# High and low activations side by side: five matmuls for six in a float32r encoder step

## The chip, the cores and the metric

One NeuronCore of one Trainium2 chip runs the whole program. The metric is device time in microseconds of one execution, as the median of several.

## The reference

One layer of a streaming encoder for 512 prompt frames and 32 sample frames, which share the weights. Cut to what matters (float32, D_MODEL 1024, D_FF 2816):

```python
def mixer(xn, conv_prev, w_in, ln_g, ln_b, w_s, b_s, conv_w, w_pa, w_pb, w_o):
    z = xn @ w_in                      # 1024 x 7168: u_a | v_a | B | C | h | gate_a | gate_b
    u_a, v_a, bg, cg, hh, ga, gb = jnp.split(z, SPLIT_IDX, axis=-1)
    u = jax.nn.gelu(u_a, approximate=False)
    v = layernorm(jax.nn.gelu(v_a, approximate=False), ln_g, ln_b)
    a = u * spatial_gate(v, w_s, b_s)  # per 128 positions: tril(w_s[g]) @ v + b_s[g]
    xc = jnp.concatenate([conv_prev, cg * hh], axis=1)
    conv = conv_w[0] * xc[:, :L] + conv_w[1] * xc[:, 1:L + 1] + conv_w[2] * xc[:, 2:]
    m = sigmoid(ga) * (a @ w_pa) + sigmoid(gb) * (bg * conv @ w_pb)
    return m @ w_o, xc[:, -2:], v

x = x + mixer(rmsnorm(x, norm_mix), ...)
x = x + (silu(xn2 @ w_gate) * (xn2 @ w_up)) @ w_down     # xn2 = rmsnorm(x, norm_ffn)
y = rmsnorm(x, norm_final)
```

## The kernel before

All activations lie features first: 128 features on the partitions, the N = 544 frames (512 + 32) on the free axis, in two halves of 272. A float32 product is made of three float32r products: weights and activations are each split in a high part (a cast to float32r) and a low part (what the cast left), and `act_hi x w_hi + act_lo x w_hi + act_hi x w_lo` is summed in PSUM (lines 423, 424 and 425).

The weights come in **units**: 1 MB, eight blocks (k) of 128 x 256 (two output tiles, i = 0 and 1), for the two down products 12 or 10 blocks of 128 x 128 (one output tile). There are two slots for raw, high and low weights. SyncE loads a unit, ScalarE makes the high part (`split_hi`, line 645; line 650 with the norm's gain in 8 operations, called the hi pass), VectorE the low part (`split_lo`, lines 848 and 854, the lo pass). Both engines do this in program order for the next unit, between their work on the tiles of this one.

TensorE makes one output tile after another: `product_half` for h = 0 and 1, each over all k, three matmuls of 272 columns for each k. Tiles go alternately to two **pairs** of PSUM banks of `ps_main` (one bank a half); a pair must be free (`pair_free`, semaphore `dve_out`) before its next tile. VectorE takes a tile out of PSUM in one operation that also does arithmetic (`take_times_r`, line 861, times the row norm r; line 1153 and others).

The phases, in order: v (4 units of v_a; gelu, then each tile is turned by TensorE to token order, `turn_v`, line 455, through `ps_t` and `ps_g` by turns, and `take_v` copies it); mix (4 rounds of 4 units: C, h, B, u_a; `convolve`, `times_b`, `mix_positions`, which multiplies v by w_s into `ps_g`, line 544, and `gate_u`); merge_a and merge_b; out; ffn_1, down_1, ffn_2, down_2 (the hidden layer in two parts). In the first round of mix VectorE also makes the layer norm's statistics (lines 922 to 950), the sample group's v rows (958, 960) and the bias (`add_bias`, line 966, from the position sums of w_s in `ps_t`). While the first unit of merge_a runs, GpSimd adds the high and low parts of x to the residual in one operation (line 1288). At the end each tile of the result is turned by TensorE (`turn_y`), ScalarE squares it (line 784), and the sums over features give the last norm (lines 630 and 631).

## Time and profile before

| | us |
|---|---|
| median of 3 runs | 944.7 (944.35 to 947.05) |
| the profiled run | 944.17 |
| its span | 942.4 |

| engine | busy us | share of the span |
|---|---|---|
| TensorE matmul (PE) | 922.2 | 98% |
| TensorE weight load (PEld) | 917.0 | 97% |
| VectorE (DVE) | 512.6 | 54% |
| ScalarE (ACT) | 259.4 | 28% |
| GpSimd (POOL) | 62.9 | 7% |

Matmuls overlap in the records: each of the 7008 records of lines 423 to 425 is about 290 ns long, but they start every 0.126 us. What a matmul costs is read from the distance between starts. The mean granted clock of TensorE over the span is 0.993 of full speed.

### The profile page before, as it was taken

The page shows a single profiled execution, that of the slowest core. Times are in us where ns is not written, and L with a number is a line of the kernel's source. Part 1 is how long each engine was busy: PE and PEld are TensorE (multiplying, and loading weights), DVE is VectorE, ACT ScalarE, POOL GpSimd, SP SyncE. Part 2 cuts the span into 40 slices and gives each one's busy share as a digit, 9 for nine tenths or more (in the row PEclk, how much of TensorE's full clock was granted, in tenths as well). Part 3 has the DMA queues.
Part 4 walks back from the last instruction along what each step waited for, and adds up shares of the span by engine and source line. Part 5 has one row for each costly group of instructions (what it writes and reads, how often), then busy time and mean ns, then how long its engine had stood idle before and what let it go on. Part 6 is the DMA issues. An engine that isn't in the chain of part 4 may idle for free.

```text
span 942.4 us, 17750 instructions
## 1 busy us (share of the span) xinstructions
PE 922.2 (98%) x7273; PEld 917.0 (97%) x7273; DVE 512.6 (54%) x923; ACT 259.4 (28%) x378; POOL 62.9 (7%) x64
## 2 busy tenths in 40 slices
PE   6999999999998999999999999999999999999995
PEld 6999999999998999999999999999999999999995
DVE  4567777666566333355578655555533355555452
ACT  7333332223233333222211211222212122112331
POOL 0000010000004000000024200000000000000330
PEclk8999999999999999999999999999999999999998
DMA  9221232221222222222222222222223422221312
GB/s 282 94 73 63 90 96 90 86 73 64 89 89 70 72 85 88 90 89 89 89 90 90 90 90 90 89 89 67 67 84 116 134 82 80 78 65 48 90 48 95
DMA packets 90230, 83.50 MB, mean 89 GB/s; under 512 B 1612, under 2 KB 88756, under 8 KB 90196
## 3 DMA queue, kind: packets, MB, share of 16 engines
q1 hardware_dynamic: 90196, 83.03, 28.0%
...
## 4 chain that ended last, share of the span: by engine, by line
PE 97%; DMA 1%; issue 0%; SPq 0%; DVE 0%; ACT 0%; ACTq 0%; DVEq 0%
PE ps_main L425 32%; PE ps_main L423 31%; PE ps_main L424 31%; DMA tok<-in_x_prompt_dram 1%; PE ps_g L544 1%; PE ps_g L455 0%; PE ps_t L455 0%; PE ps_g L545 0%; PE ps_g L464 0%; PE ps_t L529 0%; PE ps_t L448 0%; SPq L325 0%; PE ps_main L630 0%; ACT tok L808 0%; ACTq L109 0%
## 5 line engine op out<-in xcount | busy, mean ns | idle before, releaser
L423 PE MATMUL ps_main<-act_hi,w_hi 128*128 128x272 f32 x2336 | 676.5, 290 | 3.2 <-DVE sig L861 3.2
L425 PE MATMUL ps_main<-act_hi,w_lo 128*128 128x272 f32 x2336 | 677.5, 290 | 0.0
L424 PE MATMUL ps_main<-act_lo,w_hi 128*128 128x272 f32 x2336 | 672.8, 288 | 0.0
L423 PEld LDWEIGHTS ps_main<-act_hi,w_hi 128*128 128x128 f32 x2336 | 440.8, 189 | 4.3 <-DVE sig L861 3.4
L424 PEld LDWEIGHTS ps_main<-act_lo,w_hi 128*128 128x128 f32 x2336 | 441.4, 189 | 0.2 <-issue 0.2
L425 PEld LDWEIGHTS ps_main<-act_hi,w_lo 128*128 128x128 f32 x2336 | 440.1, 188 | 0.0
L645 ACT CAST w_hi<-w_raw 128x2048 fp32r<-128x2048 f32 x50 | 95.3, 1906 | 283.6 <-PE ps_main L425 283.5
L848 DVE TENSOR_TENSOR w_lo<-w_raw,w_hi 128x2048 fp32r<-128x2048 f32 x50 | 128.0, 2559 | 48.2 <-ACT w_hi L645 48.0
L650 ACT ACTIVATE w_hi<-w_raw,g_cols 128x256 fp32r<-128x256 f32 x224 | 92.5, 496 | 97.8 <-PE ps_main L425 97.4
L854 DVE SCALAR_TENSOR_TENSOR w_lo<-w_raw,g_cols,w_hi 128x256 fp32r<-128x256 f32 x224 | 91.4, 480 | 47.6 <-ACT w_hi L650 47.3
L1153 DVE TENSOR_TENSOR gate_sb<-ps_main,r_all 128x544 f32<-128x544 f32 x22 | 16.0, 725 | 73.6 <-PE ps_main L425 73.3
L755 ACT ACTIVATE gate_sb<-gate_sb 128x544 f32<-128x544 f32 x22 | 14.5, 659 | 109.4 <-DVE gate_sb L1153 109.4
L1316 POOL TENSOR_TENSOR y_sum<-y_sum,y_sq 128x544 f32<-128x544 f32 x7 | 18.8, 2686 | 376.1 <-ACT y_sq L784 376.1
L861 DVE TENSOR_TENSOR sig<-ps_main,r_x 128x544 f32<-128x544 f32 x16 | 11.5, 723 | 46.6 <-PE ps_main L425 46.6
L732 ACT ACTIVATE sig<-sig 128x544 f32<-128x544 f32 x16 | 10.5, 659 | 78.9 <-DVE sig L861 78.9
L1187 DVE TENSOR_TENSOR resid<-resid,ps_main 128x544 f32 x8 | 5.8, 721 | 39.5 <-PE ps_main L425 39.5
L1162 DVE TENSOR_TENSOR up_sb<-ps_main,r_all 128x272 f32<-128x272 f32 x44 | 19.2, 436 | 8.2 <-PE ps_main L425 8.2
L1206 DVE TENSOR_TENSOR x_last<-resid,ps_main 128x272 f32<-128x272 f32 x16 | 7.0, 436 | 29.4 <-PE ps_main L425 29.3
L1168 DVE TENSOR_TENSOR act_lo<-up_sb,act_hi 128x272 f32 x44 | 19.5, 443 | 5.5 <-DVE act_hi L1167 0.2
L1166 DVE TENSOR_TENSOR up_sb<-up_sb,gate_sb 128x272 f32<-128x272 f32 x44 | 19.5, 443 | 3.5
L1273 POOL COPY v_stage<-tok 128x512 f32 (+1 forms) x8 | 5.3, 661 | 220.1 <-PE ps_g L545 173.3
L1167 DVE CAST act_hi<-up_sb 128x272 f32 x44 | 13.3, 302 | 6.6 <-DVE up_sb L1166 3.5
...
## 6 DMA issues: line engine op xcount, KB each, us to landing
...
```

What stands on the lines that cost most here:

```text
L423: pe.matmul(out, whi, xhi, start=(k == 0), stop=False)
L424: pe.matmul(out, whi, xlo, start=False, stop=False)
L425: last = pe.matmul(out, wlo, xhi, start=False, stop=(k == blocks - 1))
L645: act.copy(w_hi[:, slot, :], w_raw[:, slot, :]).then_inc(hi_ready, 1)
L650: last = act.activation(w_hi[:, slot, at], w_raw[:, slot, at], ACT.Copy, scale=g1_cols[:, k:k + 1])
L848: dve.tensor_tensor(w_lo[:, slot, :], w_raw[:, slot, :], fbits(w_hi[:, slot, :]), ALU.subtract).then_inc(lo_ready, 1)
L854: last = dve.scalar_tensor_tensor(w_lo[:, slot, at], w_raw[:, slot, at], g1_cols[:, k:k + 1], fbits(w_hi[:, slot, at]), ALU.mult, ALU.subt ...
L1153: dve.tensor_tensor(halves(gate_sb[:, i, :]), ps_main[:, i, :, 0:HALF], halves(r_all[:]), ALU.mult).then_inc(dve_out[i], 2)
L1162: dve.tensor_tensor(x, psum_half(p, 1, i, h), r_all[:, cols], ALU.mult).then_inc(dve_out[i], 1)
L1166: link(dve.tensor_tensor(x, x, gate_sb[:, i, cols], ALU.mult))
L1168: dve.tensor_tensor(act_lo[:, block, cols], x, fbits(act_hi[:, block, cols]), ALU.subtract).then_inc(h_ready, 1)
L1316: pool.tensor_tensor(y_sum[:], y_sum[:], y_sq[:, slot, :], ALU.add).then_inc(ysum_done, 1)
```

## The change

- The high and the low part of the activations are one tile `feat`: for each block and half 272 high columns and behind them the 272 low columns of the same frames. The high weights then stream 1088 columns a block in three matmuls: for each half 364 (272 high and the first 92 low columns, into columns 0 to 363 of the half's bank), and one of 360 (the other 180 low columns of both halves) into a third bank. The low weights stream the high columns of each half, 272 and 272, as before, and add to the high sums. A block step is five matmuls, and the order is k outermost, both halves inside.
- The low sums now stand in PSUM columns of their own. ScalarE copies them to SBUF (`take_low`, two copies of 184 and 360 columns), VectorE adds them to the high sums (`take_sum`), and the operation that took the tile before follows from SBUF. `dve_out` counts these two.
- `ps_main` has three banks a pair; `ps_t` and `ps_g` become one `ps_m` of two banks. The turns, the turn of w_s, the position sums, the gate and the norm sums take turns in it, with new waits (`v_in_tok`, `bias_ready`, `y_in_tok`). The last turn of y uses `ps_main`.
- Work that was done by halves (merge_b, out, hidden, x_last) is done on 544 columns.
- The states are turned after merge_a and stored after the loads of merge_b.

```diff
-        act_hi, hi_at = sb("act_hi", [P, 3 * KD, N], F32R)
-        act_lo, lo_at = sb("act_lo", [P, 3 * KD, N], F32R)
+        feat, act_at = sb("feat", [P, 3 * KD, 2, N], F32R)
+        BLOCK = 8 * N
+        hi_at, lo_at = act_at + KD * BLOCK, act_at + KD * BLOCK + KD * BLOCK // 2
...
-        ps_main = ctx.enter_context(nc.psum_tensor("ps_main", [P, 2, 2, 512], F32))
-        ps_t = ctx.enter_context(nc.psum_tensor("ps_t", [P, 2, 512], F32))
-        ps_g = ctx.enter_context(nc.psum_tensor("ps_g", [P, 2, 512], F32))
-        ps_misc = [ps_t, ps_g]
-        ps_blocks = [t[:].rearrange("p b (m n) -> p (b m) n", n=P) for t in ps_misc]
-        first_pair = ps_main[:, 0, :, :].rearrange("p b (m n) -> p (b m) n", n=P)
-        x_blocks = [ps_blocks[0], ps_blocks[1], first_pair, ps_blocks[0], ps_blocks[1]]
+        ps_main = ctx.enter_context(nc.psum_tensor("ps_main", [P, 2, 3, 512], F32))
+        ps_m = ctx.enter_context(nc.psum_tensor("ps_m", [P, 2, 512], F32))
+        m_blocks = ps_m[:].rearrange("p b (m n) -> p (b m) n", n=P)
+        pair_blocks = [ps_main[:, i, 0:2, :].rearrange("p b (m n) -> p (b m) n", n=P) for i in range(2)]
+        x_blocks = [m_blocks, pair_blocks[1], pair_blocks[0], m_blocks, pair_blocks[1]]
+        cols_at = 2 * P
+        sums_at = 3 * P
 
...
-            def product_half(p, j, s, i, h, blocks, x0, width, ready=None):
-
-                pair = p.pair(s, i)
-                out = ps_main[:, pair, h, 0:HALF]
-                tok_h = slice(h * HALF, (h + 1) * HALF)
+            def weights(p, s, i, k):
+
+                at = k * 2 * P + i * P if p.per_unit == 2 else k * P
+                return w_hi[:, s % 2, at:at + P], w_lo[:, s % 2, at:at + P]
+
+            def high_by_half(p, s, i, h, k, x0):
+
+                whi, _ = weights(p, s, i, k)
+                pe.matmul(ps_main[:, p.pair(s, i), h, 0:HALF + LA], whi, feat[:, x0 + k, h, 0:HALF + LA],
+                          start=(k == 0), stop=False)
+
+            def high_by_rest(p, s, i, k, x0, blocks):
+
+                whi, _ = weights(p, s, i, k)
+                pe.matmul(ps_main[:, p.pair(s, i), 2, 0:2 * LC].rearrange("p (h n) -> p h n", h=2), whi,
+                          feat[:, x0 + k, :, HALF + LA:N], start=(k == 0), stop=(k == blocks - 1))
+
+            def low_by_half(p, s, i, h, k, x0, blocks):
+
+                _, wlo = weights(p, s, i, k)
+                return pe.matmul(ps_main[:, p.pair(s, i), h, 0:HALF], wlo, feat[:, x0 + k, h, 0:HALF],
+                                 start=False, stop=(k == blocks - 1))
+
+            def product(p, s, i, blocks, x0, ready=None, behind={}):
+
                 for k in range(blocks):
-                    if ready is not None:
-                        ready(k, h)
-                    at = k * width + (i * P if p.per_unit == 2 else 0)
-                    whi = w_hi[:, s % 2, at:at + P]
-                    wlo = w_lo[:, s % 2, at:at + P]
-                    xhi, xlo = act_hi[:, x0 + k, tok_h], act_lo[:, x0 + k, tok_h]
-                    pe.matmul(out, whi, xhi, start=(k == 0), stop=False)
-                    pe.matmul(out, whi, xlo, start=False, stop=False)
-                    last = pe.matmul(out, wlo, xhi, start=False, stop=(k == blocks - 1))
-                last.then_inc(tile_half, 1)
+                    for h in range(2):
+                        if ready is not None:
+                            ready(k, h)
+                        high_by_half(p, s, i, h, k, x0)
+                    high_by_rest(p, s, i, k, x0, blocks)
+                    for h in range(2):
+                        last = low_by_half(p, s, i, h, k, x0, blocks)
+                    if k == blocks - 1:
+                        last.then_inc(tile_half, 2)
+                    if (i, k) in behind:
+                        behind[i, k]()
...
             def turn_v(t):
 
                 pe.wait_ge(gelu_done, t + 1)
+                if t:
+                    pe.wait_ge(v_in_tok, t)
+                else:
+                    pe.wait_ge(rx_ready, 1)
                 if t == 1:
                     pe.wait_ge(cols_ready, 1)
                 if t == 2:
                     pe.wait_ge(ws_copied, 1)
-                if t > 2:
-                    pe.wait_ge(v_in_tok, t - 1)
...
+            def turn_ws():
+
+                pe.wait_ge(v_in_tok, 2)
+                pe.wait_ge(ws_loaded, 16)
+                for g in range(KD):
+                    last = pe.transpose(m_blocks[:, g, :], ws_in[:, g, :], ident[:, :])
+                last.then_inc(ws_turned, 1)
...
                 pe.wait_ge(ws_ready, 1)
-                pe.wait_ge(v_in_tok, KD - 1)
+                pe.wait_ge(v_in_tok, KD)
                 for b in range(2):
-                    last = pe.matmul(ps_t[:, b, :], ones[:, :], ws_t[:, b * KD // 2:(b + 1) * KD // 2, :].rearrange("p g i -> p (g i)"),
+                    last = pe.matmul(ps_m[:, b, :], ones[:, :], ws_t[:, b * KD // 2:(b + 1) * KD // 2, :].rearrange("p g i -> p (g i)"),
                                      start=True, stop=True)
...
@@ -540,24 +581,21 @@
 
                     if i == 1:
                         pe.wait_ge(gate_out, g)
+                    elif isinstance(j, int):
+                        pe.wait_ge(bias_ready, KD)
                     for c in range(CH):
-                        pe.matmul(ps_g[:, 0, c * P:(c + 1) * P], v_stage[:, c, :], ws_stage[:, :], start=True, stop=True)
-                    pe.matmul(ps_g[:, 1, 0:NS], v_stage[0:NS, CH, :], ws_stage[0:NS, 0:NS],
+                        pe.matmul(ps_m[:, 0, c * P:(c + 1) * P], v_stage[:, c, :], ws_stage[:, :], start=True, stop=True)
+                    pe.matmul(ps_m[:, 1, 0:NS], v_stage[0:NS, CH, :], ws_stage[0:NS, 0:NS],
...
-            def turn_y(j, s):
+            def turn_y(j, s, out=ps_m):
 
                 pe.wait_ge(dve_out[s], p.out_before(j, s) + 2)
-                turn_tokens(ps_misc[s], x_last[:, s, :]).then_inc(y_turned, 1)
+                wait(pe, y_in_tok, 2 * j + s)
+                turn_tokens(out, x_last[:, s, :]).then_inc(y_turned, 1)
+
+            def turn_last():
+
+                pe.wait_ge(dve_out[0], p.out_before(3, 0) + 2)
+                pe.wait_ge(dve_out[1], p.out_before(3, 1) + 2)
+                turn_tokens(ps_main[:, 0, :, :], x_last[:, 1, :]).then_inc(y_turned, 1)
...
+            def take_low(p, j, s, i, out):
+
+                pair = p.pair(s, i)
+                act.wait_ge(tile_half, 2 * p.tile(j, s, i) + 2)
+                x = halves(out)
+                act.copy(x[:, :, 0:LA], ps_main[:, pair, 0:2, HALF:HALF + LA])
+                act.copy(x[:, :, LA:HALF],
+                         ps_main[:, pair, 2, 0:2 * LC].rearrange("p (h n) -> p h n", h=2)).then_inc(low_ready, 1)
+
...
 
             def mix(j):
                 split_hi(p, j, 0, norm=True)
+                take_low(p, j, 0, 0, c_sb[:, 0, :])
                 if isinstance(j, int):
 
                     act.wait_ge(msq_done, 2)
                     act.activation(root[:], msq[:], ACT.Sqrt).then_inc(root_done, 1)
+                take_low(p, j, 0, 1, c_sb[:, 1, :])
                 split_hi(p, j, 1, norm=True)
+                wait(act, a_ready, 2 * j)
+                for i in range(2):
+                    take_low(p, j, 1, i, u_sb[:, i, :])
                 split_hi(p, j, 2, norm=True)
+                for i in range(2):
+                    take_low(p, j, 2, i, u_sb[:, i, :])
                 split_hi(p, j, 3, norm=True)
                 for i in range(2):
+                    take_low(p, j, 3, i, u_sb[:, i, :])
                     act.wait_ge(dve_out[i], p.out_before(j, 3, i) + 2)
...
-            def take_times_r(p, j, s, i, out, r):
-
-                done(p, j, s, i)
-                dve.tensor_tensor(halves(out), ps_main[:, i, :, 0:HALF], halves(r[:]),
-                                  ALU.mult).then_inc(dve_out[i], 2)
-
-            def psum_half(p, s, i, h, a=0, b=HALF):
-                return ps_main[:, p.pair(s, i), h, a:b]
-
-            def done(p, j, s, i, h=1):
-                dve.wait_ge(tile_half, 2 * p.tile(j, s, i) + h + 1)
-
+            def take_sum(p, j, s, i, out, low):
+
+                dve.wait_ge(low_ready, p.tile(j, s, i) + 1)
+                pair = p.pair(s, i)
+                dve.tensor_tensor(halves(out), ps_main[:, pair, 0:2, 0:HALF], halves(low),
+                                  ALU.add).then_inc(dve_out[pair], 1)
+                dve.wait_ge(dve_out[pair], p.out_before(j, s, i) + 1)
+
+            def take_times_r(p, j, s, i, out, r, low=None):
+
+                take_sum(p, j, s, i, out, out if low is None else low)
+                dve.tensor_tensor(out, out, r[:], ALU.mult).then_inc(dve_out[i], 1)
 
...
-            def split_block(x, block, signal):
-
-                link(dve.tensor_copy(act_hi[:, block, :], x))
-                dve.tensor_tensor(act_lo[:, block, :], x, fbits(act_hi[:, block, :]), ALU.subtract).then_inc(signal, 1)
+            def split_block(x, block, signal, per=1):
+
+                link(dve.tensor_copy(hi_of(block), halves(x)))
+                dve.tensor_tensor(lo_of(block), halves(x), fbits(hi_of(block)), ALU.subtract).then_inc(signal, per)
 
...
+                    wait(dve, a_ready, 2 * j)
+                take_sum(p, j, 1, i, prod[:], u_sb[:, i, :])
                 c = c_sb[:, i, :]
-                dve.tensor_tensor(xc[:, 2:2 + HALF], c[:, 0:HALF], psum_half(p, 1, i, 0), ALU.mult)
-                dve.tensor_tensor(xc[:, 2 + HALF:2 + NP], c[:, HALF:NP], psum_half(p, 1, i, 1, 0, H1P), ALU.mult)
-                dve.tensor_tensor(xc[:, NP + 4:N + 4], c[:, NP:N], psum_half(p, 1, i, 1, H1P),
-                                  ALU.mult).then_inc(dve_out[i], 2)
+                dve.tensor_tensor(xc[:, 2:2 + NP], c[:, 0:NP], prod[:, 0:NP], ALU.mult)
+                dve.tensor_tensor(xc[:, NP + 4:N + 4], c[:, NP:N], prod[:, NP:N],
+                                  ALU.mult).then_inc(dve_out[i], 1)
...
             def times_b(j, i):
                 if i:
                     dve.wait_ge(b_ready, 2 * j + i)
-                done(p, j, 2, i)
+                take_sum(p, j, 2, i, prod[:], u_sb[:, i, :])
                 y = conv[:, i, :]
-                dve.tensor_tensor(prod[:, 0:HALF], y[:, 0:HALF], psum_half(p, 2, i, 0), ALU.mult)
-                dve.tensor_tensor(prod[:, HALF:NP], y[:, HALF:NP], psum_half(p, 2, i, 1, 0, H1P), ALU.mult)
-                dve.tensor_tensor(prod[:, NP:N], y[:, NP + 2:CV], psum_half(p, 2, i, 1, H1P),
-                                  ALU.mult).then_inc(dve_out[i], 2)
+                dve.tensor_tensor(prod[:, 0:NP], prod[:, 0:NP], y[:, 0:NP], ALU.mult)
+                dve.tensor_tensor(prod[:, NP:N], prod[:, NP:N], y[:, NP + 2:CV],
+                                  ALU.mult).then_inc(dve_out[i], 1)
...
                 for i in range(2):
-                    block = H0 + 2 * j + i
-                    for h in range(2):
-                        cols = slice(h * HALF, (h + 1) * HALF)
-                        x = up_sb[:, cols]
-                        done(p, j, 1, i, h)
-                        dve.tensor_tensor(x, psum_half(p, 1, i, h), r_all[:, cols], ALU.mult).then_inc(dve_out[i], 1)
-                        dve.wait_ge(dve_out[i], p.out_before(j, 1, i) + h + 1)
-                        if h == 0:
-                            dve.wait_ge(silu_done, f0 + 2 * j + i + 1)
-                        link(dve.tensor_tensor(x, x, gate_sb[:, i, cols], ALU.mult))
-                        link(dve.tensor_copy(act_hi[:, block, cols], x))
-                        dve.tensor_tensor(act_lo[:, block, cols], x, fbits(act_hi[:, block, cols]),
-                                          ALU.subtract).then_inc(h_ready, 1)
+                    if i:
+                        dve.wait_ge(h_ready, 2 * (f0 + 2 * j + i))
+                    x = up_sb[:]
+                    take_times_r(p, j, 1, i, x, r_all, acc[:, i, :])
+                    dve.wait_ge(dve_out[i], p.out_before(j, 1, i) + 2)
+                    dve.wait_ge(silu_done, f0 + 2 * j + i + 1)
+                    link(dve.tensor_tensor(x, x, gate_sb[:, i, :], ALU.mult))
+                    split_block(x, H0 + 2 * j + i, h_ready, 2)
...
             def take_x2(j, s, first=False):
                 if not first:
                     dve.wait_ge(ysq_done, 2 * j + s - 1)
-                for h in range(2):
-                    cols = slice(h * HALF, (h + 1) * HALF)
-                    done(p, j, s, 0, h)
-                    dve.tensor_tensor(x_last[:, s, cols], resid[:, 2 * j + s, cols], psum_half(p, s, 0, h),
-                                      ALU.add).then_inc(dve_out[s], 1)
-
-            def take_y(j, s):
+                x = x_last[:, s, :]
+                take_sum(p, j, s, 0, x, x)
+                dve.tensor_tensor(x, x, resid[:, 2 * j + s, :], ALU.add).then_inc(dve_out[s], 1)
+
```

## Rows read from the trace of the kernel before

**Rows 1.** The page: busy time by engine, and the chain that ended last
```profile
PE 922.2 (98%) x7273; PEld 917.0 (97%) x7273; DVE 512.6 (54%) x923; ACT 259.4 (28%) x378; POOL 62.9 (7%) x64
...
PE 97%; DMA 1%; issue 0%; SPq 0%; DVE 0%; ACT 0%; ACTq 0%; DVEq 0%
```

**Rows 2.** TensorE's waits: line, who ended them, us, times, longest
```profile
PE ps_t L448 <- DMA tok<-in_x_prompt_dram: 5.1, 2, 3.0
PE ps_main L423 <- DVE sig L861: 3.2, 1, 3.2
PE ps_main L470 <- DMA g_rows<-in_norm_mix_dram: 2.3, 1, 2.3
```

**Rows 3.** Stretches: from:to, length, busy us (records) PE, PEld, DVE, ACT, POOL, PEclk, DMA, GB/s
```profile
13.00:20.00 7.00, 6.78 (x36) 6.39 (x37) 4.32 (x8) 6.04 (x12) 0.00 (x0) 0.56 1.12 302
...
178.00:229.00 51.00, 51.00 (x405) 50.68 (x404) 33.07 (x77) 14.28 (x35) 1.98 (x7) 1.00 0.25 82
...
290.00:295.00 5.00, 2.07 (x17) 1.85 (x15) 5.00 (x2) 0.00 (x0) 2.43 (x1) 1.00 0.00 0
...
478.00:525.00 47.00, 47.00 (x376) 47.00 (x375) 37.36 (x51) 6.42 (x4) 18.88 (x15) 1.00 0.28 90
...
600.00:650.00 50.00, 50.00 (x400) 50.00 (x399) 25.82 (x44) 11.62 (x9) 0.00 (x0) 1.00 0.26 79
```

**Rows 4.** Timeline of TensorE, start of the first tile: start us, us, what
```profile
16.12 0.43 PE L425 MATMUL ps_main<-act_hi,w_lo 128*128 128x272 f32 x1
...
20.20 0.43 PE L425 MATMUL ps_main<-act_hi,w_lo 128*128 128x272 f32 x1
```

**Rows 5.** Float32 passes: timeline, group by shape, chain in order of time
```profile
100.61 1.88 PE L529 MATMUL ps_t<-ws_t,ones 128*128 128x512 f32 x4
...
L529 PE MATMUL ps_t<-ws_t,ones 128*128 128x512 f32 x4 | 1.9, 592 | 0.0
...
117.57 0.89 PE ps_g L544 x8
```

**Rows 6.** The chain at the end: two matmuls of one column
```profile
931.04 0.22 PE ps_main L631 x2
```

**Rows 7.** Timeline of TensorE at the gap in merge_a
```profile
291.78 0.29 PE L425 MATMUL ps_main<-act_hi,w_lo 128*128 128x272 f32 x1
...
295.27 0.39 PE L423 MATMUL ps_main<-act_hi,w_hi 128*128 128x272 f32 x1 [3.21 <-DVE sig L861]
```

**Rows 8.** Groups of ScalarE: count, busy us and mean ns, idle before
```profile
L706 ACT COPY ws_t<-ps_t 128x1024 f32<-128x1024 f32 x1 | 1.0, 998 | 0.0
...
L703 ACT COPY cols<-ps_g 128x64 f32<-128x64 f32 x1 | 0.2, 195 | 0.0
```

**Rows 9.** Timeline of VectorE and ScalarE in v
```profile
30.03 0.72 DVE L861 TENSOR_TENSOR gelu_v<-ps_main,r_x 128x544 f32<-128x544 f32 x1
...
30.78 0.66 ACT L700 ACTIVATE gelu_v<-gelu_v 128x544 f32<-128x544 f32 x1 [5.09 <-DVE gelu_v L861]
...
33.08 3.31 ACT L650 ACTIVATE w_hi<-w_raw,g_cols 128x256 fp32r<-128x256 f32 x8
```

**Rows 10.** Timeline of VectorE, first round of mix
```profile
81.25 3.04 DVE L922 BATCH_NORM_STATS2 stats<-tok 128x6 f32<-128x512 f32 x5
...
89.75 0.70 DVE L861 TENSOR_TENSOR c_sb<-ps_main,r_x 128x544 f32<-128x544 f32 x1
```

**Rows 11.** Timeline of ScalarE and VectorE, last unit of that round
```profile
111.62 3.31 ACT L650 ACTIVATE w_hi<-w_raw,g_cols 128x256 fp32r<-128x256 f32 x8 [10.48 <-PE ps_main L425]
...
120.82 2.14 DVE L966 SCALAR_TENSOR_TENSOR bs_all<-ps_t,cols,bs_all 128x128 f32<-128x128 f32 x8
```

**Rows 12.** Timeline of GpSimd and VectorE, first unit of merge_a
```profile
282.88 9.56 POOL L1288 TENSOR_TENSOR resid<-act_hi,act_lo 128x4352 f32<-128x4352 f32 x1 [9.32 <-DVE act_lo L976]
...
283.54 11.04 DVE L848 TENSOR_TENSOR w_lo<-w_raw,w_hi 128x2048 fp32r<-128x2048 f32 x1 [0.75 <-ACT w_hi L645]
```

**Rows 13.** Timeline of ScalarE at the end
```profile
929.88 0.66 ACT L784 ACTIVATE y_sq<-x_last 128x544 f32<-128x544 f32 x1 [7.33 <-DVE x_last L1206]
```

274 lines of the change are left out of this document (156 added, 118 removed).

## The prediction

> **What bounds the kernel now.** I read the share of the engines first. TensorE is busy 98% of the span, VectorE 54%, ScalarE 28%, and the chain that ended last is 97% TensorE, nearly all of it the three matmul lines 423, 424 and 425 [rows 1]. The list of TensorE's waits has three entries, 10.6 us together, and only one of them, 3.2 us at line 423, is a wait inside the stream of products [rows 2]. So the time is the number of matmuls times their spacing, plus starts and ends, and anything that makes TensorE wait is paid in full.
>
> The spacing comes from the stretches. Between 600 and 650 us 400 records touch the stretch; they start within 50.29 us, so one matmul of 272 columns takes 125.7 ns [rows 3]. At 2.4 GHz and one column a cycle the columns alone are 113.3 ns. So 12.4 ns of each are something else. At the kernel's start the granted clock is at the lower level, 1.2 GHz, and 18 matmuls go from 16.12 to 20.20 us, 226.7 ns each [rows 4]; that is 272 columns at 1.2 GHz and nothing beside.
>
> **The question of the change: is that 12.4 ns one price for each matmul, or one for each column?** The change streams the same 1632 columns for one weight block pair (6 x 272 before; 364 + 364 + 360 + 2 x 272 after) in 5 matmuls in place of 6. There are 140 output tiles, 124 of them with 8 block steps, 8 with 12 and 8 with 10: 1168 steps.
> - Per matmul: 1168 x 12.4 ns = 14.5 us saved.
> - Per column: no more is saved than the small fixed part of a matmul. A pass of 512 columns at half a column a cycle (line 529) is 1.88 us for four with the last one 0.592 us long, so 429 ns each against 426.7 of columns [rows 5]: 2 ns are fixed there. 1168 x 2 = 2.3 us saved.
> - By the weight load: one-column matmuls at lines 630 and 631 come 0.11 us apart (0.22 us for two), which can only be the load of 128 x 128 weights [rows 6]. 0.11 is close to 0.1257, so the short matmuls could be held by their weight loads. Then a long one would run at its columns (364/2.4 + 2 = 154 ns) and the step would fall from 754 ns (6 x 125.7) to 154 + 154 + 152 + 2 x 125.7 = 711, 50 us in all.
>
> I take the first. The last matmul before the 3.5 us gap at 291.78 us has nothing loading behind it and is as long as the others, 0.29 us [rows 7], and the passes of line 544, with 128 columns at half a column a cycle (0.107 us) and as large a load, take 0.89 us for eight, 0.111 each [rows 5]. So the load is not what holds 272 columns at 0.1257. Between per matmul and per column no row decides, since the kernel has one width of this type only; that the 12.4 ns vanish altogether at 1.2 GHz looks more like a start that a slow stream covers than like a slower column. Both ends stay in the range.
>
> The Trainium skill speaks against the change here: the page "TensorE: Matmul & The Clock Gate", section "Back-to-back issue gap", gives a warm matmul as N/2.4 + 2.5 ns. By it 272 columns would be 115.8 ns, which the measured 125.7 contradicts, and the change would save 1168 x 2.5 ns = 2.9 us instead of 14.5, which is the result of the second case.
>
> **What is added beside the products.** Low sums of the high weights now have PSUM columns of their own, so each tile needs two ScalarE copies of 184 and 360 columns (take_low) and one VectorE sum of 544 (take_sum), and then the operation that was there, now from SBUF. ScalarE copies 1024 columns from PSUM in 998 ns and 64 in 195 [rows 8], that is 0.84 ns a column; 184 and 360 are 0.30 and 0.44 us. Queued I take 0.66 us; 0.55 and 0.8 are the ends. The sum and the operation after it are each like line 861, 0.72 us [rows 9]. So a tile is free of its PSUM pair about 2.1 us after its last matmul instead of 0.7 us. In the loops this lies beside other work: one tile takes 5.9 us and the other pair is being filled. VectorE is busy 33 of 51 us in a round of mix, and 37 of 47 in out [rows 3]; the change adds 0.72 us a tile, 6 us to each. Worked through in order for a round of mix, the least slack is at times_b(0): unit 1 ends at 23.7 us of the round, convolve(1) at 29.0, the lo pass behind it at 32.3, the sum and the product free the pair at 33.9, and tile 6 wants it at 35.6. So 0 for the loops; if that cover were gone, it would be paid in each of four rounds. Nor does moving the two state stores on SP's queue behind merge_b's loads cost anything: no load waits for them. ready(k) now wants block 7 after 5.2 us instead of its first half after 2.6, and the chain of 0.66 + 4 x 0.72 + 0.44 + gaps, 4.6 us, just fits.
>
> It does not lie beside other work in six places:
> 1. First turn of v. The r products are there at 29.93; VectorE took the tile at 30.03 and gelu ran 30.78 to 31.44, just as TensorE came to the turn (line 455, 31.44) [rows 9]. One more VectorE operation: 0.8 us.
> 2. Turn of w_s. ps_t and ps_g become one ps_m, so turn_ws in the middle of tile 3 (about 42.4) waits for take_v(1). ScalarE: gelu(0) to 32.15, low 32.8, VectorE's two to 34.4, gelu(1) to 35.1, the gain columns to 36.1, hi pass 3.31 us [rows 9] to 39.4. VectorE: lo pass, as long, to 42.65, sum and multiply to 44.1, take_v to 45.0. 2.7 us.
> 3. Second tile of mix. VectorE took it at 89.75, after statistics and centring that begin at 81.25, 8.5 us [rows 10]. V is the end of v's last tile, 72.6. After: low, sum, multiply and gelu to V + 2.8, hi pass V + 6.1, lo V + 9.35, first take V + 10.8, those 8.5 us, and the second take done at V + 20.75. TensorE wants the pair at V + 18.9: 1.8 us. Before it had 1.3 us to spare.
> 4. Bias. mix_positions(0) of the first round writes ps_m, so it now waits for bias_ready, that is add_bias. Behind the waiting instruction stands the whole of TensorE's queue. F is the end of unit 2 (111.6). Before, add_bias ended at 122.96, F + 11.4 [rows 11], and TensorE ran the gate at 117.57 [rows 5]. After: low 0.66, hi pass 3.3, lo pass 3.26, sample rows 2.7, bias 2.14, F + 12.1. TensorE is there at F + 5.9: 6.2 us.
> 5. The first unit of merge_a. GpSimd's 9.56 us operation holds VectorE's split_lo, which takes 11.04 us [rows 12] where an undisturbed one takes 2.3, until 294.5. Its start slides by the sum and by the low copy, 1.0 us, and the take that frees the pair is longer by 0.8: resume 1.8 us later, and two tiles' savings are lost in the wait: 2.0 us. The gap grows from 3.5 to about 5.5 us.
> 6. The tail. x_last was there at 929.88 [rows 13]; now low, sum, add: 1.7 us. Start of ffn_1, where the last VectorE work of out, the lo pass and the root follow each other: 0.5 us.
> Sum 0.8 + 2.7 + 1.8 + 6.2 + 2.0 + 1.7 + 0.5 = 15.7 us.
>
> **The clock.** The granted clock stayed at full through the 3.5 us gap (290 to 295 us), and was 0.56 of full between 13 and 20 us [rows 3], after the 5.1 us of waits for the tokens [rows 2]. The new gaps of 6.2 and 5.5 us are longer than any that it stayed full through. If after each the lower level holds as long as at the start (15.5 to 20.65 us, 23 matmuls that cost 0.101 us more each [rows 4]), it costs 2.3 us, twice 4.6; if not, 0. I take 4.6, since both gaps are far above 3.5.
>
> The profiled run took 944.17 us with a span of 942.4 and stands 0.5 us under the median 944.7. **Sum: 944.2 - 14.5 + 15.7 + 4.6 = 950.0 us.** The likeliest case alone ranges from 943 (clock stays, bias wait shorter) to 956.
>
> **Rivals.**
> - The extra is per column. 944.2 - 2.3 + 20.3 = 962. For it: 512 columns at half rate show only 2 ns fixed. Against it: no loss at 1.2 GHz.
> - The short matmuls are held by their weight loads, so that the result falls on the other side. Place: every high block of the stream. Price: 754 to 711 ns a step, 50.7 us; the waits grow by some 2 us as tiles get shorter: 944.2 - 50.7 + 22 = 916. It decides as soon as a step saves more than 20.3/1168 = 17.4 ns. For it: 0.11 beside 0.1257 us. Against it: the equal length with nothing loading, and the 0.111 us of line 544 [rows 5, 7].
> - The clock stays full, or waits of that size are covered: 944.2 - 14.5 + 15.7 = 945.4, no change that shows.
>
> **Chances.** Forecast 0.45; per column 0.27; weight loads 0.15; clock stays or waits smaller 0.10; anything else 0.03. About 0.3%, 2.8 us, is what a measurement here can tell from no change. Faster: the third case and a little, 0.20. Same: the fourth and the low edge of the forecast, 0.24. Slower: the rest, 0.56. The range 940 to 966 holds the forecast, the per-column case and the fourth, some 0.78; it leaves out 916.
>
> **What will show it.** Records of a 364-column matmul: 164 ns apart if the extra is per matmul, 168 if per column, 154 if weight loads held them; 272 columns behind 272 still 126. A step of five is 742, 752 or 711 ns. TensorE's waits should list line 544 behind VectorE's bias with about 6 us, a turn of w_s with 2.7, the second tile of unit 1 in mix with 1.8 and the first product of merge_a's second unit with 5.5. The granted clock should be under 1.00 after the two long ones. I am wrong if the 364-column matmul is off these, if the loops show waits in every round, or if the clock doesn't fall.

## The result, and the profile after

| | before | after |
|---|---|---|
| median | 944.5 us (944.35 to 947.05) | 964.6 us (962.2 to 966.31, 4 runs) |
| profiled execution, span | 944.17, 942.4 us | 966.31, 964.6 us |
| mean granted clock of TensorE | 0.993 | 0.978 |

The ratio is 1.0204 with a 95% interval of 1.0172 to 1.0237: 2% slower. The direction and the range of the forecast hold, 950.0 us as its likeliest value doesn't: the time is 14.6 us above it and 1.4 us inside the upper end of the range.

The page of the changed kernel, engine shares and the clock in 40 slices:

```profile
PE 929.2 (96%) x6105; PEld 923.3 (96%) x6105; DVE 587.5 (61%) x896; ACT 348.6 (36%) x659; POOL 69.7 (7%) x64
...
PEclk7999989999999999999999999999999999999997
```

TensorE has fewer matmuls and is still what bounds the kernel; VectorE went from 54 to 61% and ScalarE from 28 to 36% [rows 1]. A 9 in the clock's row stands for 0.90 or more, so between the ends only one slice shows a fall, the 8 of 121 to 145 us, where the longest wait of the next view lies; the shorter falls need the stretches further down. TensorE's waits (line, who ended them, us in total, times, longest):

```profile
PE ps_m L587 <- DVE bs_all L1073: 6.1, 1, 6.1
PE ps_m L481 <- DMA tok<-in_x_prompt_dram: 5.5, 2, 3.6
PE ps_main L435 <- DVE sig L973: 4.9, 1, 4.9
PE ps_main L503 <- DMA g_rows<-in_norm_mix_dram: 2.4, 1, 2.4
PE ps_m L552 <- DVE tok L1023: 2.2, 1, 2.2
PE ps_main L488 <- DVE x_last L1300: 2.0, 1, 2.0
PE ps_main L435 <- DVE c_sb L973: 1.9, 1, 1.9
PE ps_m L488 <- ACT gelu_v L767: 0.7, 1, 0.7
```

Each entry that is not a DMA happens once, and none is in a loop's later rounds. Before there was one such wait, 3.2 us [rows 2].

Now the stream itself, a timeline of TensorE (start us, us, what; "x2" puts two neighbours of one line together), 600 us into the run, where before stood six matmuls of 272 columns, 125.7 ns each [rows 3]:

```profile
599.72 0.50 PE L435 MATMUL ps_main<-feat,w_hi 128*128 128x364 f32 x2
600.05 0.33 PE L441 MATMUL ps_main<-feat,w_hi 128*128 128x360 f32 x1
600.22 0.41 PE L447 MATMUL ps_main<-feat,w_lo 128*128 128x272 f32 x2
600.47 0.50 PE L435 MATMUL ps_main<-feat,w_hi 128*128 128x364 f32 x2
...
601.22 0.50 PE L435 MATMUL ps_main<-feat,w_hi 128*128 128x364 f32 x2
...
601.98 0.50 PE L435 MATMUL ps_main<-feat,w_hi 128*128 128x364 f32 x2
```

From 599.72 to 601.98 are three steps: 753 ns a step. Six matmuls took 6 x 125.7 = 754. The saving of a whole matmul in each step is not there: about 1 ns, or 1168 x 1 = 1.2 us in all, instead of 14.5 us. By the records' starts the five are 171, 166, 168, 124 and 124 ns apart.

The clock, by stretches (from:to, length, busy us and records of PE, PEld, DVE, ACT and POOL, PEclk, DMA share, GB/s):

```profile
45.50:49.00 3.50, 3.49 (x16) 3.50 (x17) 0.00 (x0) 1.01 (x1) 0.41 (x1) 0.55 0.69 237
98.30:103.50 5.20, 5.19 (x24) 5.19 (x25) 5.13 (x15) 0.00 (x0) 0.10 (x1) 0.67 0.11 30
132.00:138.00 6.00, 6.00 (x24) 5.71 (x25) 4.21 (x7) 0.66 (x1) 1.07 (x3) 0.55 0.47 163
313.50:319.00 5.50, 5.50 (x22) 5.50 (x23) 1.45 (x2) 3.95 (x10) 0.00 (x0) 0.56 0.54 185
...
132.00:139.00 7.00, 7.00 (x31) 6.71 (x32) 4.21 (x7) 0.66 (x1) 1.07 (x3) 0.61 0.41 140
...
600.00:650.00 50.00, 50.00 (x334) 50.00 (x333) 29.66 (x34) 15.26 (x24) 0.00 (x0) 1.00 0.27 84
...
46.00:52.00 6.00, 6.00 (x36) 5.99 (x36) 0.06 (x1) 1.69 (x3) 1.09 (x1) 0.78 0.31 106
```

TensorE had the lower of its two levels, 1.2 GHz, for part of the first four stretches, which begin where it resumes behind a wait: the turn of w_s (2.2 us), mix's second tile (1.9), the bias (6.1) and merge_a (4.9). A granted clock of 0.55 over 3.5 us means 2 x 0.45 x 3.5 = 3.2 us at the lower level; the four make 3.2, 3.4, 5.4 and 4.8 us. Before, the clock stayed at 1.00 through its gap of 3.5 us in the profiled execution [rows 3].

### The profile page after: what moved, and what is told of

Its sections match the earlier page's. It is cut to its first block, busy times and chain, and to the rows that moved or that the text cites. A ratio compares the mean times of both kernels' runs of the same rounds, so it can differ in the third digit from the quotient of the medians.

```text
span 964.6 us, 15553 instructions
## 1 busy us (share of the span) xinstructions
PE 929.2 (96%) x6105; PEld 923.3 (96%) x6105; DVE 587.5 (61%) x896; ACT 348.6 (36%) x659; POOL 69.7 (7%) x64
## 4 chain that ended last, share of the span: by engine, by line
PE 91%; DVE 4%; issue 2%; ACT 1%; DMA 1%; SPq 0%; ACTq 0%; DVEq 0%
PE ps_main L435 39%; PE ps_main L447 29%; PE ps_main L441 19%; DVE w_lo L958 1%; DMA tok<-in_x_prompt_dram 1%; PE ps_m L587 1%; ACT w_hi L712 1%; PE ps_m L488 1%; DVE tok L1057 0%; DVE stats L1029 0%; PE ps_m L497 0%; PE ps_m L588 0%; DVE gelu_v L973 0%; DVE bs_all L1073 0%; DVE gelu_v L966 0%
## 5 line engine op out<-in xcount | busy, mean ns | idle before, releaser
L435 PE MATMUL ps_main<-feat,w_hi 128*128 128x364 f32 x2336 | 592.0, 334 | 6.7 <-DVE sig L973 4.9
L447 PE MATMUL ps_main<-feat,w_lo 128*128 128x272 f32 x2336 | 484.9, 288 | 0.0
L447 PEld LDWEIGHTS ps_main<-feat,w_lo 128*128 128x128 f32 x2336 | 418.5, 189 | 0.0
L441 PE MATMUL ps_main<-feat,w_hi 128*128 128x360 f32 x1168 | 385.7, 330 | 0.0
L435 PEld LDWEIGHTS ps_main<-feat,w_hi 128*128 128x128 f32 x2336 | 373.1, 192 | 8.4 <-DVE sig L973 5.1
L441 PEld LDWEIGHTS ps_main<-feat,w_hi 128*128 128x128 f32 x1168 | 221.3, 189 | 0.0
L705 ACT COPY acc<-ps_main 128x184 f32<-128x184 f32 x92 | 28.8, 313 | 320.8 <-PE ps_main L447 320.8
L966 DVE TENSOR_TENSOR gate_sb<-ps_main,acc 128x544 f32<-128x544 f32 x22 | 15.9, 725 | 49.0 <-ACT acc L706 48.8
L966 DVE TENSOR_TENSOR acc<-ps_main,acc 128x544 f32<-128x544 f32 x24 | 17.3, 721 | 45.6 <-ACT acc L706 45.6
L706 ACT COPY acc<-ps_main 128x360 f32<-128x360 f32 x92 | 43.0, 467 | 0.0
L966 DVE TENSOR_TENSOR up_sb<-ps_main,acc 128x544 f32<-128x544 f32 x22 | 15.9, 722 | 23.2 <-ACT acc L706 23.2
L847 ACT ACTIVATE gate_sb<-gate_sb 128x544 f32<-128x544 f32 x22 | 14.5, 659 | 37.3 <-DVE gate_sb L973 37.3
```

The source lines that it names most:

```text
L435: pe.matmul(ps_main[:, p.pair(s, i), h, 0:HALF + LA], whi, feat[:, x0 + k, h, 0:HALF + LA], start=(k == 0), stop=False)
L441: pe.matmul(ps_main[:, p.pair(s, i), 2, 0:2 * LC].rearrange("p (h n) -> p h n", h=2), whi, feat[:, x0 + k, :, HALF + LA:N], start=(k == 0) ...
L447: return pe.matmul(ps_main[:, p.pair(s, i), h, 0:HALF], wlo, feat[:, x0 + k, h, 0:HALF], start=False, stop=(k == blocks - 1))
L705: act.copy(x[:, :, 0:LA], ps_main[:, pair, 0:2, HALF:HALF + LA])
L706: act.copy(x[:, :, LA:HALF], ps_main[:, pair, 2, 0:2 * LC].rearrange("p (h n) -> p h n", h=2)).then_inc(low_ready, 1)
L847: act.activation(gate_sb[:, i, :], gate_sb[:, i, :], ACT.Silu).then_inc(silu_done, 1)
```

## The experiments

**What a matmul of each width costs, every other engine idle.** The kernel before, with series on TensorE alone behind its last product:

```diff
             last.then_inc(ysums_turned, 1)
 
+            pe.wait_ge(y_in_tok, KD)
+            pe.wait_ge(msq_done, 4)
...
+            many(96, lambda q: pe.matmul(banks[q % 4][:, 0:272], W[q % 4], x(q, 272), start=True, stop=True))
+            many(24, lambda q: pe.matmul(banks[q % 4][:, 0:512], W[q % 4], x(q, 512), start=True, stop=True))
...
```

> The kernel before, and behind its last product a row of series on TensorE, with every other engine idle: 96 matmuls of 272 float32r columns as a lead-in, then 24 each of 512, 448, 364, 320, 272, 256, 192 and 128 columns, over four weights and four PSUM banks; 24 of 364 with one and the same weights, data and bank; 24 of 364 whose columns come in two pieces of 182; 24 of 364 on 64 rows; 24 of 512 in plain float32; 24 of 512 float32r again; 24 of 256 in bfloat16. Theory A, every float32r column takes 0.4625 ns: 512 columns 236.8 ns, 448 207.2, 364 168.4, 320 148, 272 125.8, 256 118.4, then the floor of the weight load, 111 ns, for 192 and 128. Theory B, mine of the prediction, 12.4 ns for each matmul: 225.7, 199.1, 164.1, 145.7, 125.7, 119.1. The 512-column series decides: 237 against 226 ns. Theory C, other engines' traffic stretches the long ones in the changed kernel: B's numbers here, though the changed kernel showed 171. The series with one bank and with two pieces tell whether banks or the form of the columns cost something: 168 in both if not. bfloat16 tells whether the extra belongs to float32r: 256 columns take 107 to 109 ns if so (or the floor of 111), 118 if not. Float32 512: 429 ns, as the passes of line 529.

Groups by line (forms, durations min/median/max in ns, first and last start; 24 matmuls go over two tiles of 12, so a series runs from the first start of one line to the first start of the next):

```profile
L652 PE MATMUL ps_t<-act_hi,w_hi x12: 387/389/396, 947.3 to 952.1; 128*128 128x512 f32 x12
L653 PE MATMUL ps_t<-act_hi,w_hi x12: 362/365/369, 952.7 to 957.0; 128*128 128x448 f32 x12
L654 PE MATMUL ps_t<-act_hi,w_hi x12: 328/329/330, 957.6 to 961.1; 128*128 128x364 f32 x12
L655 PE MATMUL ps_t<-act_hi,w_hi x12: 309/309/311, 961.6 to 964.7; 128*128 128x320 f32 x12
L656 PE MATMUL ps_t<-act_hi,w_hi x12: 284/288/291, 965.1 to 967.8; 128*128 128x272 f32 x12
L657 PE MATMUL ps_t<-act_hi,w_hi x12: 279/283/283, 968.1 to 970.6; 128*128 128x256 f32 x12
```

The 24 of 364 columns run from 957.6 to 961.6, so 0.167 us each; the 24 of 512 from 947.3 to 952.7, 0.23. From the starts of the single records:

| columns | 512 | 448 | 364 | 320 | 272 | 256 | 192 | 128 |
|---|---|---|---|---|---|---|---|---|
| ns apart, median | 227 | 203 | 166 | 147 | 125 | 120 | 111 | 111 |
| at 2.4 GHz the columns take | 213.3 | 186.7 | 151.7 | 133.3 | 113.3 | 106.7 | 80.0 | 53.3 |
| the rest | 14 | 16 | 14 | 14 | 12 | 13 | | |

Theory A, 237 ns for 512, is out. The rest is a price per matmul, nearly flat, as I had taken it, but it is 2 to 4 ns higher for the wide ones than for 272. That alone is most of the 14.5 us: five would take 2 x 166.5 + 164.7 + 2 x 125.3 = 748 and six 752 (364 by the mean of its series, 166.5; 360 by that less four columns). The expected 12.4 ns of a matmul would have shrunk to 4 x 1168 = 4.7 us. But the kernel shows not even these. Columns in two pieces took 166 ns (median), 64 rows 167: no piece or row count is to blame. One bank with the same weights and data took 169, 3 ns more, and this series can't tell which of the three it was. bfloat16 took 109 for 256 columns against 120, and plain float32 429 for 512, as before [rows 5]; the rest of 12 to 16 ns was seen only with float32r.

**The step as a whole, all other engines idle.** The changed kernel, with steps behind its last product, 16 of each kind:

```diff
             last.then_inc(ysums_turned, 1)
 
+            pe.wait_ge(y_in_tok, KD)
+            pe.wait_ge(msq_done, 4)
...
+            for k in range(16):
+                pe.matmul(bank(k, 0)[:, 0:364], wh(k), xh(k, 0, 0, 364), start=k % 8 == 0, stop=False)
+                pe.matmul(bank(k, 1)[:, 0:364], wh(k), xh(k, 1, 0, 364), start=k % 8 == 0, stop=False)
+                rest(k, 92, **on(k))
+                pe.matmul(bank(k, 0)[:, 0:272], wl(k), xh(k, 0), start=False, stop=k % 8 == 7)
+                pe.matmul(bank(k, 1)[:, 0:272], wl(k), xh(k, 1), start=False, stop=k % 8 == 7)
...
```

> The changed kernel, and behind its last product, with all other engines idle, series of whole block steps: 96 x 272 as a lead-in; 16 steps of five as the kernel has them (364, 364, 360, 272, 272, adding up over 8 blocks); 16 steps of six x 272 in the order of the kernel before (high.high, high.low, low.high for each half); the five again with nothing added up; the five in the order 364, 272, 364, 272, 360, so that the weights change more often; five with 364, 364, 364, 272, 272 columns and other weights for each; five of 288, 288, 512, 272, 272; then 48 each of 364, 272 and 512. In the changed kernel a step took 171 + 166 + 168 + 124 + 124 = 754 ns, whether VectorE and ScalarE were busy or not. By the lengths of the sizes alone in the last probe (364 166.5, 272 125.3) five would be 748 and six 752. Theory 1, the other engines' traffic takes the difference: 748 here. Theory 2, what a step costs is a property of the columns streamed, however they are cut: 754 for the real five, the six, the reordered five and the 288, 288, 512, 272, 272 alike. Theory 3, the order and the weights decide (the second and third matmul of the same weights pay): the reordered five falls to 748 and the real five stays at 754. Adding up in PSUM costs nothing if the series with and without it agree.

Timeline of TensorE: the first step of the real five, then the first matmul of a step at the end and the start of each series:

```profile
965.21 0.33 PE L711 MATMUL ps_main<-feat,w_hi 128*128 128x364 f32 x1
965.38 0.33 PE L712 MATMUL ps_main<-feat,w_hi 128*128 128x364 f32 x1
965.54 0.33 PE L706 MATMUL ps_main<-feat,w_hi 128*128 128x360 f32 x1
965.71 0.29 PE L714 MATMUL ps_main<-feat,w_lo 128*128 128x272 f32 x1
965.83 0.29 PE L715 MATMUL ps_main<-feat,w_lo 128*128 128x272 f32 x1
...
976.50 0.33 PE L711 MATMUL ps_main<-feat,w_hi 128*128 128x364 f32 x1
...
977.25 0.29 PE L717 MATMUL ps_main<-feat,w_hi 128*128 128x272 f32 x1
...
988.55 0.29 PE L717 MATMUL ps_main<-feat,w_hi 128*128 128x272 f32 x1
...
1001.36 0.33 PE L730 MATMUL ps_main<-feat,w_hi 128*128 128x364 f32 x1
...
1012.60 0.33 PE L730 MATMUL ps_main<-feat,w_hi 128*128 128x364 f32 x1
```

Fifteen steps each: the real five (line 711) 11.29 us, 752.7 ns a step; the six of before (717) 11.30, 753.3; the five in the order 364, 272, 364, 272, 360 (730) 11.24, 749.3. In the same way the real five with nothing added up took 753.3, five with other weights for each 751.3, and 288, 288, 512, 272, 272 took 750.7. The five with other weights stream 364 columns where the others have 360; four columns are 1.7 ns at 2.4 GHz, so beside the others they stand at 749.6 (an estimate).

So Theory 1 falls: with VectorE and ScalarE idle the real five has the kernel's own length, and its parts too (171, 166, 168, 124, 124 ns). Theory 2, the columns alone, falls by the 4 ns between the orders. What stays is Theory 3: where the matmuls of one high block stand together, the first takes 171 and the third 168; put a low one between, and each takes 166. With other weights for each the step comes to the same 749 to 750 without any change of the order of widths, so this points to the same weight block used again by the next wide matmul, and not to a wide neighbour as such; the two low ones share a block and pay nothing. Why it costs, and why 288, 288, 512 with one block pay less, stays open. Five matmuls in the order of the change have no advantage over six.

**The order inside the changed kernel.**

```diff
                         high_by_half(p, s, i, h, k, x0)
-                    high_by_rest(p, s, i, k, x0, blocks)
-                    for h in range(2):
-                        last = low_by_half(p, s, i, h, k, x0, blocks)
+                        low_by_half(p, s, i, h, k, x0, blocks)
+                    last = high_by_rest(p, s, i, k, x0, blocks)
```

> The changed kernel with the five matmuls of a step in the order 364, 272, 364, 272, 360 (each half's low weight block right behind its high one), so that the weights change four times within a step and not once; same matmuls, same waits. With idle engines this order took 749.3 ns a step against 752.9. If it carries over: 1168 x 3.6 to 5 ns = 4.2 to 5.8 us off 964.6, so 959 to 960.5. If the order makes no difference inside the kernel: 964.6.

959.4 us (958.0 to 962.01), ratio to before 1.0142 (1.0121 to 1.0163): 5.2 us off the changed kernel by the medians, which is 1168 x 4.4 ns, and 5.9 by the ratios, since the two were timed in different sittings. The waits of TensorE for other engines are the same six; the starts are now 167, 124, 166, 125, 166 ns apart by their means, 749 a step. The step length that was found with idle engines carries over.

**The bias wait.**

```diff
                 times_b(j, 0)
+                if first:
+                    add_bias()
                 times_b(j, 1)
                 split_lo(p, j, 3, norm=True)
                 if first:
                     sample_rows()
-                    add_bias()
```

> The changed kernel with VectorE's bias step moved from behind the lo pass of unit 3 to between times_b(0) and times_b(1) of the first round, nothing else. If the wait of 6.1 us is due to that order, it goes, and with it the 6.8 us at half clock behind it (worth 3.4 us): 964.6 - 6.1 - 3.4 = 955. Rival: the 2.1 us of the bias step now delay times_b(1) and the pair it frees, and a wait of 1 to 3 us comes up at the second tile of unit 3, with its own fall of the clock: 958 to 960.

955.4 us (954.91 to 956.54): 9.2 us less. The wait of 6.1 us is gone and no other has come, so the rival is out. That leaves 3.1 us for the clock, where 2.3 stood in the prediction; but the four executions of the changed kernel lie 4.1 us apart, so the 3.1 are uncertain by more than 1 us. Stretches of this kernel:

```profile
125.00:132.00 7.00, 7.00 (x49) 6.84 (x48) 6.90 (x12) 2.55 (x4) 3.55 (x3) 1.00 0.20 50
132.00:139.00 7.00, 7.00 (x49) 6.84 (x48) 5.79 (x10) 4.46 (x11) 1.61 (x3) 1.00 0.35 121
...
46.00:52.00 6.00, 6.00 (x34) 5.99 (x35) 0.00 (x0) 1.32 (x3) 1.09 (x1) 0.72 0.39 136
```

49 matmuls and a clock of 1.00 from 132 to 139 us, where the changed kernel had 31 and 0.61.

**The residual in pieces, in the kernel before.** The gap of 3.5 us there comes from a lo pass of VectorE that takes 11.04 us beside GpSimd's operation of 9.56 us [rows 12].

```diff
-            pool.tensor_tensor(resid[:], fbits(act_hi[:, XN:XN + KD, :]), fbits(act_lo[:, XN:XN + KD, :]),
-                               ALU.add).then_inc(resid_ready, 1)
+            for m in range(KD):
+                pool.wait_ge(lo_ready, ph["merge_a"].unit(m // 2, m % 2) + 1)
+                pool.tensor_tensor(resid[:, m, :], fbits(act_hi[:, XN + m, :]), fbits(act_lo[:, XN + m, :]),
+                                   ALU.add).then_inc(resid_ready, 1)
...
-            dve.wait_ge(resid_ready, 1)
+            dve.wait_ge(resid_ready, KD)
```

> The kernel before with GpSimd's one operation of 9.56 us (the residual, hi plus lo of x) cut into eight of one block each, every one of them let go only when the next lo pass of merge_a is done. VectorE's lo pass at 283.5 should be its 2.3 us again and the gap of 3.5 us in TensorE's stream go: 944.6 - 3.2 = 941.4. Rival: the pieces of 1.2 us delay VectorE's takes in every unit, and waits of under 1 us turn up in eight places: 944 to 948.

The second one leaves the wait in the loop out, so that the eight stand back to back:

> As the run with the eight spread pieces, but the eight stand back to back. If VectorE is held only for the length of the GpSimd operation that runs, it gets in at the first or second seam: the lo pass takes 2.3 to 5 us and the gap goes, 941 to 942. If the eight hold it as the one did, the lo pass still takes 10 to 11 us and the time is 944.6.

940.8 us (940.0 to 941.38), ratio 0.9954 (0.994 to 0.9968), and 940.8 (939.79 to 942.06), ratio 0.9948 (0.9934 to 0.9961). GpSimd's and VectorE's timelines with the eight back to back, then VectorE's with them spread:

```profile
284.12 12.65 POOL L1289 TENSOR_TENSOR resid<-act_hi,act_lo 128x544 f32<-128x544 f32 x8 [9.32 <-DVE act_lo L976]
...
284.78 2.85 DVE L848 TENSOR_TENSOR w_lo<-w_raw,w_hi 128x2048 fp32r<-128x2048 f32 x1 [0.74 <-ACT w_hi L645]
```

```profile
282.74 2.29 DVE L848 TENSOR_TENSOR w_lo<-w_raw,w_hi 128x2048 fp32r<-128x2048 f32 x1 [0.75 <-ACT w_hi L645]
```

2.85 and 2.29 us in place of 11.04: VectorE waits for the GpSimd instruction that is running, not for all of them. It goes the other way too: the piece that was to run beside the lo pass took 3.41 us, the other seven 1.36 to 1.40. In both, the list of TensorE's waits holds nothing but the DMAs at the start.

The ratios make it 4.3 and 4.9 us, and the gap was 3.2. What is above it fits the clock, though no trace of it was kept: of the 36 executions of the kernel before that stand beside the experiments, four took 946.9 to 947.9 us, with a mean granted clock of 0.986, and all others have 0.988 to 0.993; with the residual in pieces none of 22 is under 0.989 and none over 942.1 us. The profiled execution of before had 0.993, so it was one in which the clock held best.

**The waits of the changed kernel taken away one after the other.** First the bias step early and the residual in pieces (on `feat`, as above):

> The changed kernel with the bias step early, as before, and with GpSimd's residual operation cut into eight pieces, each let go by a lo pass of merge_a. The wait of 4.9 us at merge_a's second unit and the 6.8 us at half clock behind it (3.4 us) should go: 955.4 - 4.9 - 3.4 = 947.1. If the clock falls anyway in that place, 950.5.

948.5 us (946.64 to 949.38), 6.9 less than with the early bias alone: 4.9 of wait, which leaves 2.0 for the clock. TensorE still waits 2.2 us for v's tokens at w_s and 1.9 for mix's second tile, as in the run before. But in this profiled execution, the shortest of the five, the granted clock stayed:

```profile
46.00:52.00 6.00, 6.00 (x45) 5.99 (x43) 1.42 (x3) 1.69 (x3) 1.10 (x1) 1.00 0.34 115
```

The same wait of 2.2 us in the same place left 0.72 to 0.78 behind it in two executions (the changed kernel, the early bias), and 1.00 in two (this one, and the one with the order changed). Of this kernel's five, the profiled one has a mean granted clock of 0.991 and the others 0.987, so the clock was lower somewhere in those. Then the other two waits:

```diff
-                    product(pv, s, i, KD, XN, behind={(t - 2, KD // 2 - 1): (turn_rows, turn_ws)[t - 2]} if t < 4 else {})
+                    product(pv, s, i, KD, XN, behind={(t - 2, (3, 5)[t - 2]): (turn_rows, turn_ws)[t - 2]} if t < 4 else {})
...
             inverse_root(2)
+            take_times_r(mix, 0, 0, 1, c_sb[:, 1, :], r_x2)
...
-            take_times_r(mix, 0, 0, 1, c_sb[:, 1, :], r_x2)
```

> As the run before it, and besides the turn of w_s two blocks later in its tile, and VectorE's second take of mix's first unit ahead of the centring of v. Left are the waits at the start (tokens), 0.7 us in v and 2.0 us at the end. If the stream of five costs what six cost, this one lands on the kernel before, less that kernel's own 3.2 us gap and plus these: 944.6 - 3.2 + 0.7 + 2.0 + 0.5 = 944.6; if five save the 3.5 ns a step that the sizes alone suggest (752 - 748), 940.5; if the 14.5 us of the prediction were there, 930.

944.3 us (943.52 to 946.62, 10 runs), ratio 0.9997 (0.9987 to 1.0006): the kernel before, to the microsecond. TensorE's waits now:

```profile
PE ps_m L481 <- DMA tok<-in_x_prompt_dram: 5.4, 2, 3.3
PE ps_main L503 <- DMA g_rows<-in_norm_mix_dram: 2.3, 1, 2.3
PE ps_main L488 <- DVE x_last L1300: 2.0, 1, 2.0
PE ps_main L435 <- DVE xc L1098: 0.9, 1, 0.9
PE ps_m L488 <- ACT gelu_v L767: 0.8, 1, 0.8
PE ps_m L552 <- DVE tok L1023: 0.7, 1, 0.7
```

Its own waits, 2.0 + 0.9 + 0.8 + 0.7 = 4.4 us, less the 3.2 of before and the 1.2 that the stream saves: nothing is left over. Such a sum is good to about a microsecond, since it leaves out where the clock fell in the other executions of before, and a longer end (below). From the changed kernel to this one 20.3 us went: waits of 6.1 + 4.9 + 1.5 (2.2 less 0.7) + 1.0 (1.9 less 0.9) = 13.5, and 6.8 that no wait holds, most of it the clock's.

**Can either be beaten?** The mended kernel in the better order, and the two that put the kernel before beside it, in one sitting on one chip:

> The mended kernel (944.3 us) in that order of the five: 944.3 - 4.2 to 5.8 = 938.5 to 940.1, which would be the fastest so far by a microsecond; 944.3 if the order is worth nothing.

> The kernel before with GpSimd's operation in eight spread pieces again, on the same chip as the two others, to stand beside them: 940.8.

```diff
                     pe.matmul(out, whi, xhi, start=(k == 0), stop=False)
-                    pe.matmul(out, whi, xlo, start=False, stop=False)
-                    last = pe.matmul(out, wlo, xhi, start=False, stop=(k == blocks - 1))
+                    pe.matmul(out, wlo, xhi, start=False, stop=False)
+                    last = pe.matmul(out, whi, xlo, start=False, stop=(k == blocks - 1))
```

> That kernel with the six matmuls of a step in the order high.high, low.high, high.low for each half, so that the weights change at nearly every matmul instead of two times in three. If it is the change of weights that saves, six gain too: a few ns a step, 936 to 939. If it only matters behind a long matmul, 940.8.

| | us | ratio to before |
|---|---|---|
| mended, in the order 364, 272, 364, 272, 360 | 941.4 (938.96 to 943.05) | 0.9953 (0.9937 to 0.9969) |
| before, residual in spread pieces | 940.5 (939.54 to 941.62) | 0.9945 (0.9931 to 0.996) |
| the same with the low matmul in the middle | 940.8 (940.38 to 942.06) | 0.9952 (0.9937 to 0.9967) |

By the medians the order gained 3.0 us, less than the 4.2 expected as the least. But the mended kernel had been timed in another sitting; by the ratios to the kernel before of the same sitting, 0.9997 and 0.9953, it is 4.2. The step is 749 ns as it should be. In the two profiled executions this one's first sum of a tile came 1.0 us later (30.09 against 29.11 us), and that is the clock at the start and no part of the order: the first products start at 15.58 and 15.43 us, but from 18.6 to 20.8 us the granted clock is 0.50 in this one and 1.00 in the other, 2.2 us at the lower level.

Six matmuls gain nothing from the order: 940.5 and 940.8 us. The three kernels lie within one microsecond and their intervals overlap: the five-matmul stream at its best equals six with a one-instruction repair, and costs a copy and a sum per tile for it. Its steps are 5 to 6 ns shorter than six matmuls', 6 to 7 us in all. In the profiled executions that goes into its four waits inside the kernel and at the end (2.0 + 0.9 + 0.7 + 0.7 = 4.3 us) and into a longer end: from the start of the last product to the end of the span it takes 17.2 us (922.35 to 939.5), and six take 13.4 (926.51 to 939.9), of which only 2.0 are the listed wait. The two repaired kernels with six lie about 5 us under the kernel before.

## Why the prediction was right or wrong

**The saving of the stream, 14.5 us: wrong.** The step that failed is "I take the first", the choice of 12.4 ns per matmul. It took a number measured on one width for a constant that would go with the sixth matmul. The prediction's own sign says so too: alone, a matmul of 364 columns took 166 ns, not 164. Measured alone, the rest is indeed nearly a price per matmul, but 14 to 15 ns at 364 columns and 12 at 272; and in the change's own order three wide matmuls of one weight block in a row pay some 5, 0 and 3 ns more than alone, the two low ones 1 less each. Together 753 ns against 754: 1.2 us saved. The per-column rival gave the right size of the result (2.3 us, and 962 us for the kernel) for a wrong reason: 512 columns take 227 ns, not 237. Its mark, 168 ns for 364 columns, lies in the middle of the 171, 166 and 168 that the records showed, so those spacings alone could not tell; the series of widths could. The weight-load rival is out: 272 columns stayed at 124 behind the wide ones. The spacing has a floor of 111 ns at 192 and 128 columns (whether it is the load, no run tells), and nothing that this kernel streams in its products is so narrow.

By the rule of the Trainium skill ("TensorE: Matmul & The Clock Gate", "Back-to-back issue gap"), N/2.4 + 2.5 ns, I estimate 215.8 ns for 512 columns and 154.2 for 364; the float32r series show 227 and 166. For bfloat16 it fits: 109 measured for 256 columns, where it gives 109.2. That it would save only 2.9 us was nearer the result, again for another reason.

**The waits, 15.7 us: right.** In the order of the prediction, forecast and measured: first turn of v 0.8 and 0.7; turn of w_s 2.7 and 2.2; second tile of mix 1.8 and 1.9; bias 6.2 and 6.1; merge_a 2.0 more and 1.7 more (3.2 to 4.9); the end 1.7 and 2.0; the start of ffn_1 0.5 and none. Sum 14.6. These came from following each queue instruction by instruction from rows of before. merge_a's held lo pass in the changed kernel, VectorE's timeline:

```profile
301.73 10.32 DVE L952 TENSOR_TENSOR w_lo<-w_raw,w_hi 128x2048 fp32r<-128x2048 f32 x1 [1.51 <-ACT w_hi L698]
311.98 0.71 DVE L966 TENSOR_TENSOR sig<-ps_main,acc 128x544 f32<-128x544 f32 x1
312.72 0.72 DVE L973 TENSOR_TENSOR sig<-sig,r_x 128x544 f32<-128x544 f32 x1
```

**The loops, 0: right.** The copies took 313 and 468 ns where 0.30 and 0.44 us were forecast (groups of ScalarE, 600 to 650 us), the sum 0.72:

```profile
L706 ACT COPY acc<-ps_main 128x360 f32<-128x360 f32 x8 | 3.7, 468 | 0.0
L705 ACT COPY acc<-ps_main 128x184 f32<-128x184 f32 x8 | 2.5, 313 | 26.7 <-PE ps_main L447 26.7
```

TensorE runs through the whole of that stretch, 50.00 of 50.00 us.

**The clock, 4.6 us: right in kind, too small.** In the profiled execution the lower level lay behind the bias and merge_a for 5.4 and 4.8 us, and behind the two waits of about 2 us for 3.2 and 3.4. At 272 columns a matmul takes 226.7 ns there and 125.7 at the upper level [rows 3, 4], so 0.45 of each of these microseconds is lost: 2.4 + 2.2 for the two that were forecast at 2.3 each, and 1.4 + 1.5 for the two that were not, 7.5 us by this estimate. By the medians, taking the bias wait away gave back 3.1 us above the wait, the merge_a wait 2.0, the other two 1.6 (4.1 us for 2.5 us of waits): 6.7 in all, with the single shares uncertain by more than 1 us. The failed step is "twice": I counted only gaps longer than the 3.5 us that the clock had stood through, and it fell behind gaps of 1.9 and 2.2 us too, in some executions. One gap that passed, in one execution, was no bound.

The sum again, with what was measured, against the profiled execution: 944.2 - 1.2 + 14.6 + 7.5 = 965.1, and 0.5 more of waits for DMAs at the start; it took 966.3. Of the 0.7 us left over, 0.6 lie in the end of the kernel, beside its wait: from the start of the last product to the end of the span it is 13.4 us before (929.08 to 942.4) and 16.0 after (948.6 to 964.6), of which 2.0 are in the list.

**The range, 940 to 966: it holds, with luck.** Its upper end was drawn for the per-column case, whose reason turned out wrong, and the time lies 1.4 us under it. Of the 14.6 us above the likeliest value 13.3 are the stream's (1.2 saved for 14.5) and 2.1 to 2.9 the clock's, less 1.1 of smaller waits. The three cases that the range is said to hold have chances of 0.45, 0.27 and 0.10, which is 0.82 and not 0.78, unless part of them falls outside.
